# Two transformer blocks in float32: a round's score products put into one run of tiled matmuls

### What does this kernel compute?

```python
logits = jnp.einsum('bhqd,bhkd->bhqk', qc, k).astype(jnp.float32) * scale + bias[None]
return jax.nn.softmax(jnp.where(causal, logits, NEG), axis=-1)
...
a = probs(q1, k1) - lam * probs(q2, k2)
return jnp.einsum('bhqk,bhke->bhqe', a.astype(v.dtype), v)
```

### What does the change do?

The scores of all four blocks are issued in one run, directly behind the values of the round before, after two dense steps of the round (one in the dilated rounds; with no step and no values ahead in rounds 0 and 8). They now go to four places: r = 0 and r = 2 to the banks T0 and T1 that the turns use, r = 1 to O1, r = 3 to S0 and S1. The order alternates the maps, and the product (1, 1) waits until (0, 1) is done, as both write O1. VectorE reads blocks in the order 0, 2, 1, 3. The turns, the sums of squares and the turned dilated values now also wait until the scores in their bank have been read; the turns stay at their step numbers.

```diff
-TURNS = {4: (5, 9, 9, 13, 17, 23), 5: (5, 9, 9, 15, 21, 28)}
-LAST_TURNS = (5, 9, 9, 12, 15, 20)
+TURNS = {4: (9, 9, 17, 23), 5: (9, 9, 21, 28)}
+LAST_TURNS = (9, 9, 15, 20)
+SCORES = ((0, 0), (1, 0), (0, 2), (1, 2), (0, 1), (1, 3), (0, 3), (1, 1))
+SCORED = ((0, 2), (1, 2), (0, 1), (0, 3), (1, 1))
+READABLE = {(0, 0): 1, (0, 2): 1, (1, 0): 2, (1, 2): 2, (0, 1): 5, (1, 1): 5, (0, 3): 5, (1, 3): 5}
+READ_ORDER = (0, 2, 1, 3)
-DILATED_TURNS = {24: (2, 5, 9, 11, 11, 15, 19, 20), 21: (1, 4, 8, 8, 9, 13, 13, 18)}
+DILATED_TURNS = {24: (4, 9, 11, 15, 19, 20), 21: (3, 8, 8, 13, 13, 18)}
...
+        def scores_of(m, r):
+            if r == 3:
+                return SB_[m][:, :]
+            if r == 1:
+                return O1[:, 2 * P * m:2 * P * m + 2 * P]
+            return TB[m][:, 0:P] if r == 0 else TB[m][:, P:S]
...
+            def pair_scores(i):
                 qk_ = qk if i < 8 else qk_dil
+                if i >= 1:
+                    pe.wait_ge(turned0, 3 * i)
+                    pe.wait_ge(sc_read, 8 * i)
+                    if two_maps(i - 1):
+                        pe.wait_ge(turned1, turned_other(i - 1, 3))
+                if i in (6, 7):
+                    pe.wait_ge(o_rs, i - 5)
+                for m, r in SCORES:
+                    n, h = P * (r + 1), slice(64 * m, 64 * m + 64)
+                    if (m, r) == (1, 1):
+                        pe.wait_ge(sc_ready, 5 * i + SCORED.index((0, 1)) + 1)
+                    ins = pe.matmul(scores_of(m, r), qk_[h, i % 2, 0, P * r:P * r + P], qk_[h, i % 2, 1, 0:n],
                                     start=True, stop=True)
+                    if (m, r) in SCORED:
                         ins.then_inc(sc_ready, 1)
...
             def turn(i, n):
...
+                if n == 0:
+                    pe.wait_ge(sc_read, 8 * i + 4)
...
             def pair_squares(i):
...
+                pe.wait_ge(sc_read, 8 * min(i + 1, 7) + 6)
...
-                pair_scores(i, 0)
-                pair_scores(i, 1)
-                fill(i, 0, values)
                 if i >= 1:
+                    fill(i, 0, 2)
                     pair_values(i - 1)
-                pair_scores(i, 2)
-                fill(i, values, scores2)
+                pair_scores(i)
+                fill(i, 2 if i else 0, squares)
                 if i >= 5:
                     pair_squares(i - 1)
-                fill(i, scores2, turn0)
+                fill(i, squares, turn0)
                 turn(i, 0)
-                fill(i, turn0, scores3)
-                pair_scores(i, 3)
-                fill(i, scores3, turn1)
+                fill(i, turn0, turn1)
                 turn(i, 1)
...
             def turn_dilated_values(p):
...
+                pe.wait_ge(sc_read, 8 * (p + 8) + 6)
...
-                pair_scores(i, 0)
-                pair_scores(i, 1)
-                dilated_fill(i, 0, turned)
-                turn_dilated_values(p)
-                dilated_fill(i, turned, values)
-                if i > 8:
-                    pair_values(i - 1)
-                pair_scores(i, 2)
-                dilated_fill(i, values, turn0)
...
+                if i > 8:
+                    dilated_fill(i, 0, 1)
+                    pair_values(i - 1)
+                pair_scores(i)
+                dilated_fill(i, 1 if i > 8 else 0, turned)
+                turn_dilated_values(p)
+                dilated_fill(i, turned, turn0)
                 turn(i, 0)
...
             for i in range(8):
                 first, kinds, _ = ROUNDS[i]
-                pair_logits(i, 0)
-                pair_logits(i, 1)
+                for r in READ_ORDER[0:3]:
+                    pair_logits(i, r)
                 split_lo((first + 2) % SLOTS)
...
-                pair_logits(i, 2)
                 split_lo((first + 3) % SLOTS)
```

More of the change, by code:

```diff
@@ L459, in w_out_half @@
             return ((T0, O0, O1), (T1, G0, G1))[h][t - 5]
-        def scores_at(r):
-            return P if r == 1 else 0
+        def scores_of(m, r):
[4 more added lines that the diff above has]
+            return TB[m][:, 0:P] if r == 0 else TB[m][:, P:S]
         def gate_of(i, t):
@@ L846, in fill @@
                     step(i, n)
-            def pair_scores(i, r):
-                n, at_ = P * (r + 1), scores_at(r)
+            def pair_scores(i):
                 qk_ = qk if i < 8 else qk_dil
[L852 to L858, removed]
+                if i >= 1:
[10 more added lines that the diff above has]
+                    ins = pe.matmul(scores_of(m, r), qk_[h, i % 2, 0, P * r:P * r + P], qk_[h, i % 2, 1, 0:n],
                                     start=True, stop=True)
-                    if r >= 1:
+                    if (m, r) in SCORED:
                         ins.then_inc(sc_ready, 1)
@@ L909, in _ @@
                 steps = KU * len(ROUNDS[i][1])
-                values, scores2, turn0, scores3, turn1, turn2 = LAST_TURNS if i == 7 else TURNS[len(ROUNDS[i][1])]
+                squares, turn0, turn1, turn2 = LAST_TURNS if i == 7 else TURNS[len(ROUNDS[i][1])]
                 if i == 0:
@@ L1175, in _ @@
                 steps = 24 if i < 11 else 21
-                turned, values, turn0, norm_q, scores3, turn1, norm_k, turn2 = DILATED_TURNS[steps]
+                turned, turn0, norm_q, turn1, norm_k, turn2 = DILATED_TURNS[steps]
                 p = i - 8
@@ L1194, in _ @@
                     dilated_norm_sums(p + 1, 0)
-                dilated_fill(i, norm_q, scores3)
-                pair_scores(i, 3)
-                dilated_fill(i, scores3, turn1)
+                dilated_fill(i, norm_q, turn1)
                 turn(i, 1)
@@ L1356, in exps @@
                 for m in range(2):
-                    act.wait_ge(sc_read, 8 * i + 2 * r + m + 1)
+                    act.wait_ge(sc_read, 8 * i + 2 * READ_ORDER.index(r) + m + 1)
                     act.activation(probs_[:, m, p:p + P * (r + 1)], probs_[:, m, p:p + P * (r + 1)], ACT.Exp, scale=-1.0,
@@ L1983, in pair_logits @@
             def pair_logits(i, r):
-                n, at_, p = P * (r + 1), scores_at(r), ROWOFF[r]
+                n, p = P * (r + 1), ROWOFF[r]
                 probs_ = probs if i < 8 else probs_dil
@@ L1989, in pair_logits @@
                 for m in range(2):
-                    dve.wait_ge(sc_ready, 6 * i + (1 if r <= 1 else 2 * r - 1) + m)
+                    dve.wait_ge(sc_ready, 5 * i + READABLE[m, r])
                     if i >= 1:
@@ L1994, in pair_logits @@
                     dist = dist1[:, p:p + n] if i < 8 else dist_dil[:, m, p:p + n]
-                    dve.tensor_tensor_reduce(probs_[:, m, p:p + n], SB_[m][:, at_:at_ + n], dist,
+                    dve.tensor_tensor_reduce(probs_[:, m, p:p + n], scores_of(m, r), dist,
                                              slope[:, 2 * i + m:2 * i + m + 1], 3e38, ALU.add, ALU.min,
```

### What did one profiled run look like?

One profiled execution on the slowest core, in us unless ns is written; L12 is line 12 of the kernel. 1 busy time (PEld: TensorE's weight loads), 2 busy tenths in 40 slices (PEclk: granted clock), 3 DMA queues, 4 the chain that ended last, 5 costly groups with the idle time before them and its releaser, 6 DMA issues.

```text
span 1394.0 us, 18973 instructions
## 1 busy us (share of the span) xinstructions
PE 1375.2 (99%) x6662; PEld 1105.7 (79%) x6662; DVE 875.7 (63%) x1473; ACT 584.4 (42%) x979; POOL 57.4 (4%) x119
## 2 busy tenths in 40 slices
PE   9999999999999999999998999999999999999999
PEld 7777777778988888888885787777798888888887
DVE  6666666678777777774336777766566665665221
ACT  5444545553453323223224534666445444443221
POOL 0000000000001211211000000000000000000000
PEclk9999999999999999999999999999999999999999
DMA  5222122213225555554431221111212322223332
GB/s 205 92 75 76 67 70 76 76 61 121 91 73 190 197 190 190 192 194 153 141 124 47 96 68 61 62 61 62 72 61 92 104 90 101 94 93 116 93 98 87
DMA packets 42614, 146.82 MB, mean 105 GB/s; under 512 B 5424, under 2 KB 5696, under 8 KB 42560
## 3 DMA queue, kind: packets, MB, share of 16 engines
q1 hardware_dynamic: 34592, 120.13, 26.1%
q0 software_dynamic: 7824, 25.70, 5.4%
q10 hardware_dynamic: 144, 0.26, 0.1%
HBM read 143.97 MB, written 2.10 MB: 105 GB/s over the span
## 4 chain that ended last, share of the span: by engine, by line
PE 93%; DVE 4%; ACT 2%; issue 1%; DMA 0%; SPq 0%; DVEq 0%; ACTq 0%
PE bank L634 62%; PE bank L836 13%; PE bank L652 4%; PE bank L775 3%; PE bank L858 2%; PE bank L877 2%; PE bank L950 2%; PE bank L895 1%; PE bank L742 1%; PE bank L1080 1%; PE bank L898 1%; DVE w_lo L1833 1%; DVE gate_a L2040 0%; DVE hbuf L1893 0%; PE bank L1172 0%
## 5 line engine op out<-in xcount | busy, mean ns | idle before, releaser
L1833 DVE TENSOR_TENSOR w_lo<-raw,w_hi 128x1024 fp32r<-128x1024 f32 (+1 forms) x224 | 268.0, 1197 | 160.8 <-ACT w_hi L1252 155.9
L1252 ACT ACTIVATE w_hi<-raw 128x1024 fp32r<-128x1024 f32 (+1 forms) x224 | 231.6, 1035 | 285.9 <-PE bank L634 260.7
L634 PE MATMUL bank<-h_hi,w_hi 128*128 128x512 f32 x856 | 339.5, 397 | 0.7 <-DVE w_lo L1830 0.5
L634 PE MATMUL bank<-h_hi,w_lo 128*128 128x512 f32 x856 | 334.1, 390 | 0.0
L634 PE MATMUL bank<-h_lo,w_hi 128*128 128x512 f32 x856 | 334.0, 390 | 0.0
L634 PEld LDWEIGHTS bank<-h_hi,w_hi 128*128 128x128 f32 x856 | 161.0, 188 | 41.2 <-issue 7.4
L634 PEld LDWEIGHTS bank<-h_hi,w_lo 128*128 128x128 f32 x856 | 161.1, 188 | 33.9
L634 PEld LDWEIGHTS bank<-h_lo,w_hi 128*128 128x128 f32 x856 | 161.1, 188 | 33.3 <-issue 1.0
L634 PE MATMUL bank<-f_hi,w_lo 128*128 128x512 f32 x352 | 136.9, 389 | 0.0
L634 PE MATMUL bank<-f_hi,w_hi 128*128 128x512 f32 x352 | 136.9, 389 | 0.0
L634 PE MATMUL bank<-f_lo,w_hi 128*128 128x512 f32 x352 | 136.9, 389 | 0.0
(11 more groups left out here) (351 smaller groups left out, 1954.3 us busy)
## 6 DMA issues: line engine op xcount, KB each, us to landing
raw<-in_w_up SPq DMA_DIRECT2D x66, 512.0 KB, 3.3
ada<-in_w_ada POOLq DMA_DIRECT2D x96, 256.0 KB, 3.1
raw<-in_w_mix SPq DMA_DIRECT2D x47, 512.0 KB, 3.3
raw<-in_w_down SPq DMA_DIRECT2D x32, 512.0 KB, 3.5
raw<-in_w_in SPq DMA_DIRECT2D x25, 512.0 KB, 3.3
raw<-in_w_gate SPq DMA_DIRECT2D x22, 512.0 KB, 3.2
raw<-in_w_out SPq DMA_DIRECT2D x16, 512.0 KB, 3.3
raw<-in_w_down SPq DMA_DIRECT2D x16, 384.0 KB, 3.3
```

Of the source, the lines that this page charges most:

```text
L634: last = pe.matmul(to[:, :], wt[:, slot, k, :], act_[:, rhs0 + k, :], start=(k == first and n == 0), stop=(k == K - 1 and n == 2))
L1252: act.activation(w_hi[:, s, k0:K, :], raw[:, s, k0:K, :], ACT.Copy).then_inc(hi_ready[s], 1)
L1833: dve.tensor_tensor(w_lo[:, s, k0:K, :], raw[:, s, k0:K, :], w_hi[:, s, k0:K, :].bitcast(F32), ALU.subtract).then_inc(split_ready[s], 1)
```

### What were the times without the change?

| | |
|---|---|
| time, median of 3 | 1394.62 us |
| span of the profiled execution | 1394.0 us |
| TensorE (PE) busy | 1375.2 us, 99% |
| VectorE (DVE) busy | 875.7 us, 63% |
| ScalarE (ACT) busy | 584.4 us, 42% |
| share of PE in the chain that ended last | 93% |
| dense product of a step, L836, mean | 390 ns (h_lo,w_hi), 410 ns (h_hi,w_hi) |
| dense products of a step, start to start, at 200 us | 0.23 us |
| granted TensorE clock | 0.9 or more of full speed in each of 40 slices |

### What did the forecast say?

TensorE, 99% busy, was taken to bound the kernel. Merging saves 9.6 us over 12 rounds, about 8.4 us after the new wait; with 1 us allowed for other waits, 1387 us was predicted, range 1383 to 1394.

### Did it help?

About level: a run takes 0.21% more time than it did.

The changed kernel takes 1398.9 us (median of 16 runs, 1397.34 to 1399.65), the kernel before 1395.85 us (16 runs). The ratio is 1.0021, with a 95% interval of 1.0014 to 1.0028: 3.05 us slower, where 1387 us was forecast (from the 1394.62 us of the first three runs, 7.6 us less).

A forecast was written before the change was run, and what follows sets the result against it.

The forecast's parts named there:

- The gain of merging three runs of score products: Score products on TensorE: one run in place of three drops two times 0.29 + 0.11, or 0.8 us a round.
- a new wait inside the run: Between score products (0,1) and (1,1): may cost 0.1 us a round.
- multiplied by 12: The 0.8 us saved a round was taken over 12 rounds, 9.6 us; with the new wait, about 8.4 us less.
- instead of 0.4: Each dropped score run: about 0.29 us fixed plus 0.11 us more for the dense product behind it.
- The late softmax chain: At TensorE's turn: chain about 5.4 us against 6.0 hiding it; slack falls from 5 us to under 1, holding in most rounds.
- I allow 1 us in all for waits at the turns and at the shared bank O1: Turns and bank O1, whole kernel: 1 us in all allowed for waits, slack expected to hold in most rounds.
- The way to be slower that was named: Turns wait some 1.5 us in each of 12 rounds, 18 us against 9.6 saved, ending at 1403 us; slower: chance 0.11.

### Why was the prediction wrong?

The main cause of the 3.05 us loss is new waits of TensorE behind the later place of the score products: the changed kernel's trace has 7.7 us more waiting than that of before (above all 1.05 us in each of rounds 5 and 6, up to 2.18 us at the later turns of rounds 6 and 7, 2.35 us in round 11), and 1.6 us of slow clock behind the longest wait. They used up the whole gain of the merged run. With the values and the score run at the start of rounds 5, 6 and 7, the work that round 11 waited for moved ahead, and all else of the change kept, 6.4 us of waiting and that slow stretch were gone, and the kernel took 1388.8 us instead of 1398.9, ratio to the kernel before 0.9949 (0.9935 to 0.9962).

The largest of these waits stands in the last attention round (round 11). There TensorE's dense steps need the rounded output of the pair before, whose rest (y_lo) VectorE computes behind the logits, the weights' split and the scaling of the round's own softmax. The change starts that softmax behind the values instead of at the round's start. TensorE waited 2.35 us for y_lo until 983.48, and its granted clock then fell, so that six products and a turn took 1.6 us more. With y_lo and its rounding alone moved ahead in the queues the kernel took 1393.73 us, ratio to the kernel before 0.9991 (0.9982 to 1.0).

Point by point:

- The gain of merging three runs of score products, said to be 0.8 us a round less 0.1 for a new wait inside the run, was right in the block rounds: 0.88 us a round (29.80 to 28.92). The wait between the two products that share a bank cost nothing to speak of: the run took 2.43 us where 2.1 for the columns and 0.29 fixed make 2.39. The Trainium skill's page "TensorEngine Tiling (Array Packing)", under Key Properties, says that changing the tiling mode drains TensorE. The trace shows a cost per run (0.33 us from the first to the second dense product behind it instead of 0.23) but can't put it down to that: behind a turn, which uses the whole array, it is 0.31 to 0.32 us.
- The gain was multiplied by 12, which was too much. From round 9's values to round 10's the distance grew from 26.54 to 26.73 us, where it should have fallen by 0.7. A new wait for the staged keys, at the second sum of squares of the round, took 0.44 us of that. Another 0.1 us wasn't there to be won: the last score run had followed directly on a sum of squares in float32, which breaks the dense stream by itself (0.56 us for the sum and 0.63 for the dense product behind it now), so dropping the run saved 0.3 us instead of 0.4. The rest, some 0.35 us, was not followed. That the keys come late because ScalarE's exponentials do was read from the chain only; no run took it apart.
- The late softmax chain was rightly seen at the first turn of a round: slack there was said to fall from 5 us to 0.6, and in round 4 it was 0.6.
- The step that failed is the last one, "I allow 1 us in all for waits at the turns and at the shared bank O1"; the trace has the 7.7 us and the 1.6 us above. Only the first turn was checked. Three other things hung on the place of the scores. The rest of pair 10 (y_lo) stood behind the softmax in VectorE's queue: 4 us in round 11. The score run at the round's start had hidden the wait for the output bank that VectorE's product with the gate empties: 1.05 us in each of rounds 5 and 6, where it had been 0.20. And in rounds 6 and 7 the softmax chain, 18.0 us long in round 7, reaches the later turns too: waits of 0.77, 0.55 and 2.18 us, where one of 0.89 had been. With the values and the score run at the start of rounds 5 and 6 alone the kernel took 1394.27 us.
- The 1388.8 us of the kernel without most of these waits lie near the 1387 forecast, but not by its sum: by the end of round 7 that kernel is 6.1 us ahead of the kernel before, by two traces with the same slow stretches (298.47 against 304.61 us), and at the end 6.8, so all that follows adds 0.7 us where the forecast had a third of its gain, from four dilated rounds.
- The way to be slower that was named, a wait at the turn in every round, didn't happen: the block rounds kept their whole gain. The new waits came in rounds 5 to 7 and in the dilated rounds, for four different reasons.

### What carries over to other kernels?

When a producer on the bounding engine moves later in a round, list every instruction that stands behind its consumer in the other engines' queues, not only the consumer: the queue passes the delay on to work that has nothing to do with it (here y_lo, done at 983.4 instead of 979.65 us), and a bounding engine may need that work sooner. Ask also what the piece that moves away had been hiding where it stood. A free gap in the same queues (here 1.7 us on VectorE) can take the delayed work out of the line.

### What was not expected of the hardware?

A wait of 2 us on TensorE can cost nearly twice its length. Behind the 2.35 us wait of round 11 the products started 0.43 us apart, and over those 22 us the granted clock was 0.92 instead of 1.00; 0.43 to 0.23 is about the step between the two levels, 2.4 and 1.2 GHz. It happened there in all three traces that had this wait, but not always elsewhere: the same 2.01 us wait near 864 us left eight products slow in the trace of the kernel before and none in that of the same kernel with a longer warm-up at its start, and spans of 1394.0 and 1392.5 us go with that. Behind a wait of 4.29 us near 750 us, which the change doesn't touch, the clock fell in all seven traces (0.53 to 0.77 over 7 us). Round 7's wait of 2.2 us left five products slow in the trace of the changed kernel with a longer warm-up (granted clock 0.57 over 302 to 306 us) and none in that of the changed kernel itself (1.00). The Trainium skill's page "TensorE: Matmul & The Clock Gate", section "Part 1: The HAM clock gate", says that the number of slow products at a kernel's start varies from run to run; here the traces show the same scatter behind waits in the middle of a kernel.
